# The norm's factor behind the projection in two layers of a four-layer diffusion step

## The chip, the cores and the metric

One core of a Trainium2 chip runs the whole program. The metric is the time of one execution on the device in microseconds; runs of a kernel give a median. TensorE is PE, its weight loads PEld, VectorE DVE, ScalarE ACT, GpSimd POOL and SyncE (which starts most DMAs) SP.

## The reference, cut to what matters

```
for i in range(4):                  # 0 gqa, 1 diff, 2 mlstm, 3 gqa
    shift, scale, gate = split(silu(c) @ w_mod[i] + b_mod[i], 3)
    h = x * rsqrt(mean(x * x) + eps) * norm_g[i] * (1 + scale) + shift
    q, k, v, z = split(h @ w_in, ...)          # mlstm: x_m, z
    o = mixer(q, k, v)                         # attention or chunked scan
    x = x + gate * ((o * silu(z)) @ w_out)
y = rms_norm(x, final_norm_g)
```

There are 640 tokens of 1024 features: 128 context tokens (modulated by c_ctx) and 512 latent tokens (by c). Layer 1 is differential attention with 8 heads, layer 2 a bidirectional mLSTM with 4 heads and a branch of 2048. The keys and values of layers 0, 1, 3 and the final states of layer 2 are outputs too.

## The kernel before, in words

Everything is kept transposed: x is 8 panels of 128 features by 640 tokens. A product in full float32 is made of three passes in a shorter format: an operand is split in a rounded part (hh, yh, wh) and a remainder (hl, yl, wl), and PE computes wh·hh, wh·hl and wl·hh. POOL splits the weights (L1588 to L1592). The 640 tokens are worked in two halves of 320 (a PSUM bank holds 512); the first half holds the 128 context tokens and 192 latent ones, so a term that differs between the two comes in pieces of 128, 192 and 320.

A layer begins with `normalise` on DVE and `modulate` on ACT: when PE has summed the squares (`last_panel`, L1725), ACT takes the root, DVE the reciprocal (L2809), then for each half and panel DVE multiplies x by it (L2785, L2788), ACT adds the shift and rounds (L2338 to L2344) and DVE takes the remainder (L2798, L2801). Only then can PE project. In layer 1 `unit` computes one of the 8 half-units of a head (q, k, v, z by two halves, L1752) to a bank pair `pc`; in layer 2 `project` (L1669, L1678) and `gate_unit` (L802) do so.

The order on each engine is written out by hand. In layer 1, PE goes through 5 query tiles for each of 8 heads: scores of the next tile, turning of the probabilities (`turn_p`, L2138), and between them the projections of the next head, units 0 and 1 at tile 0, then 2 and 3, 4 and 5, 6, and 7 at tile 4. ACT's `evac` copies a unit from PSUM (tanh straight from PSUM for units 6 and 7, L2534), `token_major` copies the turned values and keys (L2556 to L2558); DVE's `cache_low` (L2831) takes the remainder of the cached keys, `combine` (L3050) subtracts the two probability maps. At tile 3 to 4, PE's turn waits for `cache_low`:

```
for n in range(NN):                       # PE, n = 5 * head + tile
    scores(n + 1)                         # at tile 0 behind cache_low
    turn_p(n)
    half_units(h + 1, *((0, 1), (2, 3), (4, 5), (6,), (7,))[qt])
    if qt == 3: token_major(h + 1)
```

The last projection of a layer adds to x panel by panel (`add_gated`, L3123) and DVE squares each for the next norm (`squared`, L3133, L3134); the last panel is done by halves (`last_gated`, L3149 to L3158). In layer 2 the remainders of y (`y_low`, L1381) come from panel 4 on.

Of the kernel before, what the change touches and what calls it, by code (L numbers as in the profile page):

```python
# [19 lines left out]
F32 = mybir.dt.float32  # L20
# [106 lines left out]
def build(nc, A, O, scratch):  # L127

    kinds = ["gqa", "diff", "mlstm", "gqa"]
    with ExitStack() as ctx:  # L130
# [8 lines left out]
        hh = sb("hh", [P, KT, T], F32R)  # L139
        low = ExitStack()  # L140
        hl = sb("hl", [P, KT, T], F32R, low)
        low.close()
        hlf = sb("hlf", [P, KT, T])
# [10 lines left out]
        cond = sb("cond", [P, 2 * KT])  # L154
# [53 lines left out]
        kh = sb("kh", [P, 2, T + PAST], F32R, df)  # L208
        kl = sb("kl", [P, 2, T + PAST], F32R, df)
# [9 lines left out]
        dstat = sb("dstat", [P, 2, 8], F32, df)  # L219
# [3 lines left out]
        dss = ht[:, 1, 3 * P:3 * P + 2 * QT].rearrange("p (a c b) -> p a c b", a=2, b=1)  # L223
        modrow = ht[:, 1, P:3 * P].rearrange("p (a c) -> p a c", a=2)
# [27 lines left out]
        flag = sb("flag", [P, 1], F32, ml)  # L252
        first = ExitStack()
# [14 lines left out]
        cx = sb("cx", [P, 2, VW], F32, second)  # L268
        second.close()
# [13 lines left out]
        def y_at(r, kt):  # L283

            if r == 0:
                return hlf[:, kt, :]
            return blocks(MH + 2 if kt < MB else MH)[:, kt % MB, 0:T]
# [50 lines left out]
        yb_full = [sem(f"yb_full{h}") for h in range(MH)]  # L338
# [51 lines left out]
        HALF = ((0, 0), (320, 512))  # L390
        NH, NU, NN = 8, 8, 8 * QT
# [78 lines left out]
        def mlstm_sp(sp, seen, whole, panel):  # L470
# [62 lines left out]
            for p in range(MH):  # L533
# [9 lines left out]
                if p == MH - 1:  # L543
                    sp.wait_ge(z_made, 8 * MH)
                    sp.wait_ge(y_spill, 16 * (MH - 1))
                    load_y(hlf[:, 0:4, :], 0)
                    load_y(hlf[:, 4:8, :], 1)
# [58 lines left out]
        def mlstm_pe(pe, seen, turn, buffer, project, last_panel):  # L606
# [29 lines left out]
            def head_a(h):  # L636
                if h == 0:
                    project(0, ready=h_ready, freed_by=xm_copied)
                project(1, freed_by=xm_copied)
# [12 lines left out]
                project(0, freed_by=xm_copied)  # L652
# [9 lines left out]
                project(1, freed_by=xm_copied)  # L662
                if h + 1 < MH:
                    project(0, freed_by=xm_copied)
# [129 lines left out]
            def gate_unit(p, blk, half):  # L794

                t, c = HALF[half]
# [3 lines left out]
                for kt in range(KT):  # L800
                    for n, (w, h) in enumerate(((wh, hh), (wh, hl), (wl, hh))):
                        ins = pe.matmul(pc[:, c:c + 320], w[:, blk % 2, kt, :], h[:, kt, t:t + 320],  # L802
# [109 lines left out]
        def mlstm_act(act, seen, turn, use):  # L912
            def head_a(h):
# [10 lines left out]
                for blk in range(MB):  # L924
                    b, _ = use(False)
                    act.wait_ge(*seen(proj_done[blk % 2]))
# [3 lines left out]
                    act.copy(xm_at(blk, 0, P), acc[b][:, AO:AO + P])  # L930
                    act.copy(xm_at(blk, P, T), acc[b][:, AO + P:AO + T]).then_inc(xm_copied, 1)
# [81 lines left out]
            def from_initial(p, s):  # L1013
# [5 lines left out]
                act.activation(rinv[:, 0:256], acc[b][:, 256:512], ACT.Copy, scale=tiny[:, s % 2, 3:4])  # L1019
                act.activation(rinv[:, 256:512], pt[:, 512 * b:512 * b + 256], ACT.Copy, scale=tiny[:, s % 2, 3:4]).then_inc(t1_ready, 1)  # L1020

            def gate(p, blk, half):

                t, c = HALF[half]
                act.wait_ge(*seen(unit_done[half]))
                act.activation(blocks(p)[:, blk, t:t + 320], pc[:, c:c + 320], ACT.Silu).then_inc(z_made, 1)  # L1026
# [30 lines left out]
            def y_high(r, kt):  # L1057
# [3 lines left out]
                act.copy((hh, yh)[r][:, kt, :], y_at(r, kt)).then_inc(yhi_ready, 1)  # L1061
# [82 lines left out]
        def mlstm_dve(dve, seen, turn, use, step, add_gated, squared, last_gated):  # L1144
# [21 lines left out]
            dve.wait_ge(m_in, 16 * 10)  # L1166
# [7 lines left out]
            def head_a(h):  # L1174
                if h == 0:
                    bds(0)
                for blk in range(MB):
                    use(False)
# [31 lines left out]
            for s in range(2):  # L1210
                seen(proj_done[s], 2 * MH)
# [106 lines left out]
            def num(p, s):  # L1318
# [19 lines left out]
                else:  # L1338
                    r, rw = weight_of(p, s, d, tau, hi[:, 256:257], far[:, 256:257])
                    if d == 0:  # L1340
                        dve.wait_ge(t1_ready, 4 * p + s + 1)
                        scaled(ha, lo[:, 0:256], r, rinv[:, 0:256])
                        ins = scaled(hb, hi[:, 0:256], r, rinv[:, 256:512])
# [19 lines left out]

# [1896 lines left out]
```

## Time and profile before

| | |
|---|---|
| median of 3 runs | 2144.94 us (2139.01 to 2149.54) |
| profiled execution | 2146.69 us, span 2144.9 us, mean granted clock 0.965 |
| PE busy | 2011.4 us (94%) |
| DVE, ACT, POOL busy | 1128.4 (53%), 813.4 (38%), 654.9 (31%) us |
| layer 0 gqa, 1 diff, 2 mlstm, 3 gqa | until about 445, 915, 1746, 2090 us |

The profile gives, for each stretch, how long each engine is busy and at what clock PE was allowed to run; for each wait, the line that waited and the one that released it. PE is nearly always at work, so a reader looks at the places where it isn't, and at what could make more of them.

### The profile page before, as it was taken

The numbers are of one execution on the slowest core, as the hardware profiler recorded it, in microseconds if no ns is written. First come the engines' busy times: TensorE is split into PE (matmuls) and PEld (weight loads), VectorE is DVE, ScalarE is ACT, GpSimd is POOL, SyncE is SP. The second block draws the span as 40 slices with busy tenths as digits, with TensorE's granted clock in tenths as the row PEclk, the third lists the DMA queues.
The fourth block names the chain that finished last, engine by engine and source line by source line (L and its number), as shares of the span: only waits on it lengthen the run. The fifth ranks groups of instructions, "written<-read, shape, count | busy, mean of one in ns | idle before, by whom it ended". The sixth has DMA issues, their size and how long they took to land.

```text
span 2144.9 us, 35884 instructions
## 1 busy us (share of the span) xinstructions
PE 2011.4 (94%) x14312; PEld 1748.9 (82%) x14312; DVE 1128.4 (53%) x2376; ACT 813.4 (38%) x1853; POOL 654.9 (31%) x884
## 2 busy tenths in 40 slices
PE   6999999989999997979989999999998989999997
PEld 4788888879999996969957868688788978888887
DVE  5476675664555554486544223252153365777764
ACT  5455564334444444031141232213221034565542
POOL 1333232543344322445410111101213644233232
PEclk8999999989999998989999999999999989999999
DMA  9212213422322223134222433324245222011111
GB/s 337 65 44 81 63 41 90 129 62 77 87 78 84 72 64 111 50 54 150 97 64 74 113 106 102 108 75 123 74 143 95 71 68 63 4 52 52 42 40 50
DMA packets 301811, 180.00 MB, mean 84 GB/s; under 512 B 59589, under 2 KB 276942, under 8 KB 301646
## 3 DMA queue, kind: packets, MB, share of 16 engines
q1 hardware_dynamic: 283908, 158.13, 25.5%
q10 hardware_dynamic: 17738, 19.59, 3.4%
q8 instruction: 114, 1.87, 0.4%
q14 instruction: 51, 0.42, 0.1%
HBM read 153.25 MB, written 24.43 MB: 83 GB/s over the span
## 4 chain that ended last, share of the span: by engine, by line
PE 79%; DVE 8%; ACT 7%; DMA 2%; issue 2%; SPq 1%; ACTq 1%; DVEq 0%
PE pc L1752 21%; PE acc L1678 13%; PE acc L747 6%; PE acc L1874 4%; PE acc L1863 4%; PE acc L737 3%; PE pc L802 3%; PE pt L1885 3%; PE pt L747 3%; PE acc L2130 2%; PE acc L2118 2%; DMA out_mlstm_n<-amat 1%; PE pc L1777 1%; PE acc L1706 1%; PE pt L2138 1%
## 5 line engine op out<-in xcount | busy, mean ns | idle before, releaser
L1588 POOL TENSOR_TENSOR idle<-eps 128x1 f32<-128x1 f32 x146 | 42.1, 289 | 1424.4 <-PE pc L802 291.3
L1592 POOL TENSOR_TENSOR wl<-raw,wh 128x256 fp32r<-128x256 f32 x584 | 470.0, 835 | 11.7
L1752 PE MATMUL pc<-hh,wh 128*128 128x320 f32 x1152 | 380.5, 330 | 16.0 <-DVE hl L2798 8.0
L1752 PE MATMUL pc<-hh,wl 128*128 128x320 f32 x1152 | 362.6, 315 | 0.0
L1752 PE MATMUL pc<-hl,wh 128*128 128x320 f32 x1152 | 362.6, 315 | 0.0
L1752 PEld LDWEIGHTS pc<-hh,wh 128*128 128x128 f32 x1152 | 222.0, 193 | 27.6 <-issue 15.7
L1752 PEld LDWEIGHTS pc<-hl,wh 128*128 128x128 f32 x1152 | 223.4, 194 | 0.2 <-issue 0.2
L1752 PEld LDWEIGHTS pc<-hh,wl 128*128 128x128 f32 x1152 | 222.3, 193 | 0.0
L1589 POOL CAST wh<-raw 128x1024 fp32r<-128x1024 f32 x146 | 152.1, 1042 | 0.1
L2405 ACT COPY ht<-pt 128x512 f32<-128x512 f32 (+1 forms) x160 | 76.0, 526 | 191.3 <-PE pt L1885 191.2
L2905 DVE TENSOR_REDUCE gst<-acc 128x1 f32<-128x640 f32 (+1 forms) x160 | 113.2, 708 | 3.1 <-PE acc L1863 2.8
L2895 DVE TENSOR_TENSOR gyt<-acc,gzs 128x128 f32<-128x128 f32 x80 | 23.1, 289 | 162.0 <-PE acc L1863 153.2
L3123 DVE SCALAR_TENSOR_TENSOR x<-acc,mod,x 128x128 f32<-128x128 f32 x72 | 36.3, 547 | 121.1 <-PE acc L1678 106.2
L1863 PE MATMUL acc<-gkk,gqf 64*128 64x320 f32 (+1 forms) x576 | 95.7, 446 | 4.7 <-ACT two L2396 4.7
L1874 PEld LDWEIGHTS acc<-ht,gvt 128*64 128x64 f32 x1344 | 71.9, 136 | 28.1 <-issue 22.4
L1874 PE MATMUL acc<-ht,gvt 128*64 128x128 f32 x1344 | 91.0, 278 | 3.8 <-ACT ht L2410 3.4
L1678 PE MATMUL acc<-hh,wh 128*128 128x320 f32 x368 | 86.6, 317 | 6.6 <-DVE bdt L1183 4.1
L1678 PE MATMUL acc<-hl,wh 128*128 128x320 f32 x368 | 85.0, 313 | 0.0
L1678 PE MATMUL acc<-hh,wl 128*128 128x320 f32 x368 | 84.9, 312 | 0.0
L802 PE MATMUL pc<-hh,wh 128*128 128x320 f32 x256 | 81.2, 317 | 1.5 <-ACT r L1026 0.7
L747 PE MATMUL acc<-mv,amat 128*128 128x256 f32 (+1 forms) x344 | 80.7, 380 | 0.0
L802 PE MATMUL pc<-hl,wh 128*128 128x320 f32 x256 | 79.1, 309 | 0.0
(412 smaller groups left out, 4479.1 us busy)
## 6 DMA issues: line engine op xcount, KB each, us to landing
raw<-in_w_mod SPq DMA_DIRECT2D x144, 256.0 KB, 3.4
raw<-in_gqa_w_in SPq DMA_DIRECT2D x80, 256.0 KB, 3.5
raw<-in_diff_w_in SPq DMA_DIRECT2D x64, 256.0 KB, 3.8
raw<-in_mlstm_w_in SPq DMA_DIRECT2D x64, 256.0 KB, 3.4
raw<-in_gqa_w_out SPq DMA_DIRECT2D x36, 256.0 KB, 3.3
praw<-in_w_mod SPq DMA_DIRECT2D x32, 256.0 KB, 9.5
out_mlstm_C<-amat ACTq DMA_DIRECT2D x16, 512.0 KB, 7.1
raw<-in_mlstm_w_out SPq DMA_DIRECT2D x32, 256.0 KB, 3.2
```

The costliest lines, as they stand in the source:

```text
L737: ins = pe.matmul(acc[b][:, 0:r[1] - r[0]], mk[:, kt, i * P:(i + 1) * P], mq[:, kt, r[0]:r[1]], start=kt == 0, stop=kt == 3)
L747: return pe.matmul(dst, lhsT, rhs, start=start, stop=stop, skip_group_check=True)
L802: ins = pe.matmul(pc[:, c:c + 320], w[:, blk % 2, kt, :], h[:, kt, t:t + 320], start=kt == 0 and n == 0, stop=kt == KT - 1 and n == 2)
L1589: pool.tensor_copy(wh[:, s], raw[:, r]).then_inc(pool_step, 1)
L1592: ins = pool.tensor_tensor(wl[:, s, k:k + 2], raw[:, r, k:k + 2], wh[:, s, k:k + 2].bitcast(F32), ALU.subtract)
L1678: ins = pe.matmul(acc[b][:, c:c + 320], w[:, s, kt, :], h[:, kt, t:t + 320], start=kt == 0 and n == 0, stop=kt == KT - 1 and n == 2)
L1752: ins = pe.matmul(pc[:, c:c + 320], w[:, sl, kt, :], h[:, kt, t:t + 320], start=kt == 0 and n == 0, stop=kt == KT - 1 and n == 2)
L1863: ins = pe.matmul(acc[j][:, o:o + c1 - c0], gqf[r, g % 2, blk, q], gkk[r, g % 2, c0:c1], start=True, stop=True)
L1874: ins = pe.matmul(acc[0][HD * j:HD * j + HD, 0:P], gvt[:, g % 2, t, :], ht[:, j, i * P:(i + 1) * P], start=i == 0, stop=t == tiles[-1], sk ...
L1885: ins = pe.transpose(pt[:, 512 * j + i * P:512 * j + (i + 1) * P], gee[n % 2][:, j, i * P:(i + 1) * P], ident)
L2405: act.copy(ht[:, j, 0:w], pt[:, 512 * j:512 * j + w]).then_inc(pts_dve, 1)
L2905: step(dve.tensor_reduce(gst[:, p, j:j + 1], acc[j][:, AO:AO + w], AX.X, ALU.max, negate=True))
```

## The change

In layers 1 and 2 the reciprocal root r is no longer part of what is projected. Since h·w = r·((x·amul)·w) + shift·w (amul is norm_g·(1+scale), r varies by token), x·amul is rounded by ACT (`rounded`) and its remainder taken by DVE (`u_low`) panel by panel during the previous layer's last projection. The shifts, one for each group of tokens, are two more columns of the same operand (hh and hl are T + 2 wide, the first half has 322 columns). Behind the projection DVE multiplies by r and ACT adds the projected shift as a bias: in layer 1 `evac` is now a step on DVE (out of PSUM, with a copy of the two columns) followed by one on ACT (bias in two or three pieces, then tanh or rounding); in layer 2 DVE multiplies in place in PSUM, then ACT copies or takes Silu with the bias. The second half's root and total of squares move behind the first unit of the layer (`second_root`, `totals_open`). In layer 2, DVE's y remainders start at panel 2 in place of 4; POOL no longer waits for the norm in layer 1; `m_begin` is signalled earlier; some scratch tiles move, and one Silu at the start goes.

```diff
-        hh = sb("hh", [P, KT, T], F32R)
+        hh = sb("hh", [P, KT, T + 2], F32R)
+        SHIFTED = ((0, 322, 0), (322, T + 2, 512))
+        TOKENS = ((0, 2), (320, 512))
+        PARTS = (((0, P, 0), (P, 320, 1)), ((320, T, 1),))
+        DEFERRED = (1, 2)
...
+                def high(kt, *parts):                      # ACT, rounded()
+                    for a0, a1, g in parts:
+                        ins = act.activation(hh[:, kt, 2 + a0:2 + a1], x[:, kt, a0:a1], ACT.Copy, scale=amul[:, kt, g:g + 1])
+                    ins.then_inc(ht_full, 1)
...
+            def u_low(layer, kt, *parts):                  # DVE
+                dve.wait_ge(*seen(ht_full))
+                for a0, a1, g in parts:
+                    ins = dve.scalar_tensor_tensor(out=hl[:, kt, 2 + a0:2 + a1], in0=x[:, kt, a0:a1], scalar=amul[:, kt, g:g + 1],
+                                                   in1=hh[:, kt, 2 + a0:2 + a1].bitcast(F32), op0=ALU.mult, op1=ALU.subtract)
...
                         squared(i, p)                      # DVE, last projection
+                        if layer + 1 in DEFERRED:
+                            if p == 0:
+                                shift_low(layer + 1)
+                            u_low(layer + 1, i, (0, P, 0), (P, T, 1))
-                last_gated(outs[-1][0], layer)
+                (last_rounded if layer + 1 in DEFERRED else last_gated)(outs[-1][0], layer)
...
+            def second_root():
+                dve.wait_ge(*seen(root_ready))
+                step(dve.reciprocal(rinv[:, 320:T], rinv[:, 320:T]))
...
                 def evac(u):                               # ACT, layer 1
-                    act.wait_ge(*seen(unit_done[half]))
...
-                        act.activation(zt[:, t:t + 320], src, ACT.Tanh, scale=0.5).then_inc(zt_ready, 1)
+                    act.wait_ge(*seen(c_free[half]))
+                    for a0, a1, g in PARTS[half]:
+                        act.activation(d[:, a0:a1], d[:, a0:a1], ACT.Identity, bias=bcol[:, kind, g:g + 1], scale=SM if kind == 0 else 1.0)\
+                            .then_inc(biased, 1)
+                    done = seen(biased, len(PARTS[half]))
...
+                        act.activation(zt[:, t:t + 320], zs[:, p, t:t + 320], ACT.Tanh, scale=0.5).then_inc(zt_ready, 1)
...
+                def evac(u):                               # DVE, layer 1
+                    dve.wait_ge(*seen(unit_done[half]))
+                    if half == 0:
+                        dve.tensor_scalar(bcol[:, kind, :], pc[:, 0:2], SM if kind == 0 else 1.0, None, ALU.mult)
+                    dve.tensor_tensor(d[:, t:t + 320], pc[:, c:c + 320], rinv[:, t:t + 320], ALU.mult).then_inc(c_free[half], 1)
...
                 for n in range(NN):                        # DVE, layer 1
-                    if qt == 4 and not last:
-                        gate(NU * (h + 1) + 6)
+                    if n and h + (qt > 0) < NH:
+                        evac(NU * (h + (qt > 0)) + (1, 3, 5, 6, 7)[(qt - 1) % QT])
...
+                    if qt < 3 and not last:
+                        evac(NU * (h + 1) + 2 * qt)
...
+-                    use(False)
+                    b, _ = use(False)                      # DVE, head_a of layer 2
+                    dve.wait_ge(*seen(proj_done[blk % 2]))
+                    dve.tensor_copy(mcol[:, blk % 2, :], acc[b][:, AO - 2:AO])
+                    dve.tensor_tensor(acc[b][:, AO:AO + T], acc[b][:, AO:AO + T], rinv[:, :], ALU.mult).then_inc(xr_full, 1)
...
+                half_units(0, 0)                           # PE, start of layer 1
+                totals_open.pop()(1)
+                half_units(0, 1, 2, 3, 4)
...
-                if i == 4:                                 # DVE, layer 2's last projection
+                if i == 2:
                     dve.wait_ge(m_stored, 32)
-                if i >= 4:
-                    for kt in BACKWARD[2 * (i - 4):2 * (i - 4) + 2]:
+                if i < 6:
+                    for kt in BACKWARD[2 * (i - 2):2 * (i - 2) + 2]:
                         y_low(1, kt)
```

DVE at the end of layer 0's projection, before (acc is a finished panel in PSUM, two the squares) and with the change:

```order
L3123 SCALAR_TENSOR_TENSOR x<-acc,mod,x 128x128 [waits proj_done2,dve_step]
L3123 SCALAR_TENSOR_TENSOR x<-acc,mod,x 128x512
L3133 TENSOR_TENSOR two<-x 128x640 [waits x_ready]
L3134 TENSOR_TENSOR two<-two 128x640 [waits dve_step]
L3123 SCALAR_TENSOR_TENSOR x<-acc,mod,x 128x128 [waits proj_done0,dve_step]
```

```order
L3264 SCALAR_TENSOR_TENSOR x<-acc,mod,x 128x128 [waits proj_done2]
L3264 SCALAR_TENSOR_TENSOR x<-acc,mod,x 128x512
L3274 TENSOR_TENSOR two<-x 128x640 [waits x_ready]
L3275 TENSOR_TENSOR two<-two 128x640 [waits dve_step]
L3286 SCALAR_TENSOR_TENSOR hl<-x,amul,hh 128x128 [waits ht_full,dve_step]
L3286 SCALAR_TENSOR_TENSOR hl<-x,amul,hh 128x512
L3264 SCALAR_TENSOR_TENSOR x<-acc,mod,x 128x128 [waits proj_done0]
```

Two operations, the remainder of the finished panel, now stand between a panel's squares and the next panel's addition.

ACT in a head of layer 1 from query tile 3 to 4, before and with the change (zt is the gate's tanh, pt what PE turned):

```order
L2577 ACTIVATE ht<-dosb 128x128 [waits act_step,o_ready]
L2534 ACTIVATE zt<-pc 128x320 [waits unit_done0]
L2556 COPY vt<-pt 128x640 [waits store_k,store_v,tm_full]
L2557 COPY dkp<-pt 128x128
L2558 CAST kh<-pt 128x128
```

```order
L2696 ACTIVATE ht<-dosb 128x128 [waits act_step,o_ready]
L2641 ACTIVATE zs<-zs,ht 128x128 [waits c_free0]
L2641 ACTIVATE zs<-zs,ht 128x192
L2653 ACTIVATE zt<-zs 128x320 [waits biased]
L2675 COPY vt<-pt 128x640 [waits store_k,store_v,tm_full]
L2676 COPY dkp<-pt 128x128
L2677 CAST kh<-pt 128x128
```

The tanh, and the copies behind it, now stand behind two bias pieces that wait for DVE (c_free0) and no longer for PE alone.

DVE in the same stretch, before and with the change (kl is the remainder of the cached keys, dcomb the combined probabilities):

```order
L3045 RECIPROCAL dstat<-dstat 128x2 [waits ex_ready]
L3046 SCALAR_TENSOR_TENSOR dstat<-dstat,lamt 128x1 [waits dve_step]
L3050 SCALAR_TENSOR_TENSOR dcomb<-two,dstat 128x640 [waits pt_full,dve_step]
L2996 SCALAR_TENSOR_TENSOR zs<-zt,pc 128x320 [waits zt_ready]
L2831 TENSOR_TENSOR kl<-pt,kh 128x128 [waits tm_ready]
```

```order
L3175 RECIPROCAL ht<-ht 128x2 [waits ex_ready]
L3176 SCALAR_TENSOR_TENSOR ht<-ht,lamt 128x1 [waits dve_step]
L3180 SCALAR_TENSOR_TENSOR dcomb<-two,ht 128x640 [waits pt_full,dve_step]
L3119 TENSOR_SCALAR ht<-pc 128x2 [waits unit_done0]
L3120 TENSOR_TENSOR zs<-pc,rinv 128x320
L2953 TENSOR_TENSOR kl<-pt,kh 128x128 [waits tm_ready]
```

The multiplication of the gate's unit by r stands behind the combination of the probabilities and ahead of the remainder of the cached keys.

## Rows read from the trace of the kernel before

**Rows 1.** windows: stretch, us, busy of PE, PEld, DVE, ACT, POOL, clock, DMA, GB/s
```profile
422.00:445.00 23.00, 22.94 (x151) 21.91 (x149) 18.84 (x22) 0.02 (x1) 17.82 (x18) 1.00 0.27 78
445.00:468.00 23.00, 15.30 (x51) 12.39 (x52) 20.23 (x43) 15.48 (x36) 1.17 (x2) 0.63 0.10 30
495.00:769.00 274.00, 274.00 (x2167) 255.00 (x2165) 144.59 (x278) 124.64 (x330) 102.21 (x144) 1.00 0.28 79
915.00:945.00 30.00, 17.34 (x70) 14.18 (x69) 29.27 (x57) 16.45 (x37) 11.59 (x17) 0.72 0.49 61
```

**Rows 2.** PE's waits by line and releaser: total us, times, longest us
```profile
PE pc L1752 <- DVE hl L2798: 8.0, 4, 3.2
PE acc L1669 <- DVE hl L2801: 7.8, 2, 7.0
...
PE acc L1678 <- DVE bdt L1183: 4.1, 4, 2.0
...
PE acc L1678 <- DVE yl L1381: 3.3, 1, 3.3
...
PE acc L2040 <- DVE yl L2831: 2.6, 1, 2.6
```

**Rows 3.** timeline of DVE, end of layer 0: start, us, instruction
```profile
422.97 1.03 DVE L3133 TENSOR_TENSOR two<-x 128x640 f32<-128x640 f32 x1
...
436.27 1.01 DVE L3123 SCALAR_TENSOR_TENSOR x<-acc,mod,x 128x128 f32<-128x128 f32 x2
...
438.18 1.25 DVE L3134 TENSOR_TENSOR two<-two 128x640 f32<-128x640 f32 x1
...
445.54 2.15 DVE L2809 RECIPROCAL rinv<-rinv 128x320 f32<-128x320 f32 x1
```

**Rows 4.** timeline of PE, first units of layer 1 (end of unit 1)
```profile
467.57 0.31 PE L1752 MATMUL pc<-hl,wh 128*128 128x320 f32 x1
```

**Rows 5.** timeline of DVE, one head of layer 1, tiles 3 to 4
```profile
622.65 0.88 DVE L3050 SCALAR_TENSOR_TENSOR dcomb<-two,dstat 128x640 f32<-128x640 f32 x1
...
623.87 0.29 DVE L2831 TENSOR_TENSOR kl<-pt,kh 128x128 fp32r<-128x128 f32 x1
```

**Rows 6.** timeline of ACT, the same stretch
```profile
622.04 0.44 ACT L2534 ACTIVATE zt<-pc 128x320 f32<-128x320 f32 x1 [0.97 <-PE pc L1752]
622.81 0.69 ACT L2556 COPY vt<-pt 128x640 f32<-128x640 f32 x1 [0.33 <-PE pt L2158]
...
623.55 0.28 ACT L2558 CAST kh<-pt 128x128 fp32r<-128x128 f32 x1
```

**Rows 7.** timeline of PE, the same stretch
```profile
618.25 0.39 PE L1752 MATMUL pc<-hh,wh 128*128 128x320 f32 x1
...
621.85 0.71 PE L2156 MATMUL pt<-consts,vf 128*128 128x128 f32 x5
...
624.31 0.76 PE L2138 MATMUL pt<-consts,dcomb 128*128 128x128 f32 x5
```

**Rows 8.** timelines of ACT, POOL, then DVE, start of layer 2
```profile
928.13 0.75 ACT L2344 ACTIVATE hh<-two,mod 128x128 fp32r<-128x128 f32 x2 [0.23 <-DVE two L2788]
...
918.86 3.18 POOL L1592 TENSOR_TENSOR wl<-raw,wh 128x256 fp32r<-128x256 f32 x4
...
920.65 1.60 DVE L2788 SCALAR_TENSOR_TENSOR two<-x,amul,rinv 128x128 f32<-128x128 f32 x2
...
927.43 0.67 DVE L2788 SCALAR_TENSOR_TENSOR two<-x,amul,rinv 128x128 f32<-128x128 f32 x2
...
942.33 5.55 DVE L1149 TENSOR_TENSOR bd<-mc,wsm 128x128 f32<-128x128 f32 x12
```

**Rows 9.** windows of three us right behind three waits of PE
```profile
861.82:864.80 2.98, 2.98 (x15) 2.98 (x16) 1.77 (x3) 0.00 (x0) 1.61 (x3) 0.71 0.02 7
953.09:956.10 3.01, 3.01 (x20) 3.01 (x21) 2.94 (x4) 0.00 (x0) 1.72 (x3) 1.00 0.03 7
...
1686.08:1689.10 3.02, 3.02 (x11) 3.02 (x12) 0.00 (x0) 0.00 (x0) 1.91 (x3) 0.50 0.03 7
```

More of the change, by code:

```diff
@@ L1401, in mlstm_dve @@
                     bds(ORDER[p + 1])
+                else:
+                    for blk in range(MB):
+                        for half in range(2):
+                            gate(p, blk, half)
                 for s in range(NST):
@@ L1411, in mlstm_dve @@
                     out(0, 0, RING[(p, "o", 0)])
+                else:
+                    for blk in range(MB):
+                        for half in range(2 if blk < MB - 1 else 1):
+                            gate(p, blk, half)
                 gated(p)
@@ L2092, in diff_layer, with unit @@
                 seen.begin()
[L2094 to L2096 removed]
+                def unit(u):
+                    half = u % 2
+                    if half == 0:
                         panel_open()
[L2098 to L2099 removed]
+                    seen.back(pe, ("c", half))
+                    if u == 0:
+                        pe.wait_ge(*seen(h_ready, 2 * KT - 1))
+                    c0, c1, o = SHIFTED[half]
+                    for kt in range(KT):
+                        if u == 1 and kt == KT - 1:
+                            pe.wait_ge(*seen(h_ready))
+                        for n, (w, h) in enumerate(((wh, hh), (wh, hl), (wl, hh))):
+                            ins = pe.matmul(pc[:, o:o + c1 - c0], w[:, slot[0], kt, :], h[:, kt, c0:c1],
+                                            start=kt == 0 and n == 0, stop=kt == KT - 1 and n == 2)
+                    ins.then_inc(unit_done[half], 1)
+                    seen.lend(("c", half), c_free[half])
                 def mods_summed(*ms):
@@ L2643, in _ @@
                     gqa_layer(layer)
+                    for half in range(2):
+                        seen(c_free[half], 5 * GQ_KV)
                 else:
@@ L2647, in _ @@
                     diff_layer()
+                    for half in range(2):
+                        seen(unit_done[half], 4 * NH)
                 for s, panels in out_slots(kind, layer):
@@ L3096, in diff_layer @@
                         output(n - 1)
+                    if qt == 4 and not last:
+                        gate(NU * (h + 1) + 6)
+                    if qt == 0 and h:
+                        gate(NU * h + 7)
                     if qt == 1 and h:
@@ L3170, in _ @@
                     gqa_layer(layer)
+                    for half in range(2):
+                        seen(unit_done[half], 5 * GQ_KV)
                 else:
```

286 lines of the change are left out of this document (191 added, 95 removed).

## The prediction

> **What bounds the kernel now.** I read the busy shares first (PE 94%), then the waits of PE, then windows of equal kind, and last the timelines around each place that the edit touches. In the heads of layer 1 PE is busy for 274 of 274 us at a granted clock of 1.00, with DVE at 53% and ACT at 45% [rows 1]: there every microsecond that PE waits is added to the end. At a layer's boundary PE waits for the normalised x: while the first two units of layer 1 run, PE is busy for 15.30 of 23.00 us at a mean clock of 0.63, and the first 30 us of layer 2 show 17.34 busy at 0.72 [rows 1]. The waits behind it are those for hl, 8.0 us in four pieces at L1752, and up to 7.0 us at a time at L1669 [rows 2]. So the edit can win at two boundaries, and it can lose wherever it puts DVE or ACT work between PE's units.
>
> **Boundary 0 to 1.** The reciprocal of the first half starts at 445.54 [rows 3] and the second unit of layer 1 ends at 467.57 and 0.15, 467.7 [rows 4]: 22.2 us later. In the change the first unit needs only the last panel's split. The last panel's matmuls end about 1.3 before that reciprocal's start (sqrt and the sum lie between); from there two totals of 0.5 (my bound from two matmuls of 320) and two units of 3.6 each (618.25 to 621.85, [rows 7]) make 8.2, so unit 1 ends 6.9 behind the same mark. Gain 15.3.
>
> What it costs stands ahead of it. From 422.97 to 438.18 and 1.25, 439.4, DVE runs six pairs of squares and two additions with no pause [rows 3], and POOL splits weights for 17.82 of 23.00 us beside it [rows 1]. Five of the new subtractions for hl stand in that row before the squares that PE's last panel needs. The nearest rows: an addition of the same two pieces (128 and 512) beside POOL takes 1.01 [rows 3]; a pair of 128 and 192 takes 0.67 alone and 1.60 beside POOL's 3.18 us of subtractions [rows 8]. Five times 1.01 to 1.60 is 5.1 to 8.0; I take 6, nearer the row with the same shape. PE then waits twice, some 3.5 and 2.5, and what a wait of that size does to the clock stands in rows 9: behind 3.3 and 2.6 us [rows 2] the granted clock is 0.50 and 0.71 of full for the next 3 us, behind 2.0 us it stays 1.00 [rows 9]. At 0.50 half of 3.0 is lost, 1.5, at 0.71 some 0.9. I add 2.5 for both (0 to 3.0). Net **-6.8** (-10.2 to -4.3).
>
> **The heads of layer 1: the loss.** Take the step from query tile 3 to 4. PE ends unit 6 at 621.85 to 622.0 [rows 7]; tanh starts at 622.04 straight from PSUM, the token-major copies start at 622.81 and end at 623.83 [rows 6], cache_low on DVE starts at 623.87, 0.29 long [rows 5], and PE turns the probabilities at 624.31 [rows 7], just when its own matmuls allow it. Nothing is to spare. In the change ACT may not touch unit 6 before DVE has multiplied it, and DVE does that behind combine, which ends at 622.65 and 0.88, 623.53 [rows 5]. So: multiply and column copy 0.6, to 624.1; two bias pieces 0.75 (a pair of 128 and 192 in that form, [rows 8]), to 624.85; tanh 0.44 [rows 6], to 625.3; then token-major from 622.81 to 623.83, 1.02, to 626.35; cache_low 0.3; PE at 626.8. Before, PE had started at 624.31: **2.5 us per head**. Two smaller ones: at tile 0 tanh of unit 7 stands behind multiply and bias ahead of the rows of the modulation, about 0.35, and at tile 1 about 0.25, both bounded below by 0 and above by the 1.1 of multiply and bias together. 3.1 per head; the head loop prefetches the next head seven times: 21.7. The clock: three gaps of 2.0 to 3.3 show two falls [rows 9]; 2.5 is next to the 2.6 that lost 0.9 and short of the 3.3 that lost 1.5. I take 1.1 each, 8 (0 to 10.5). Together **+29.7** (15 to 36).
>
> By the Trainium skill (TensorE: Matmul & The Clock Gate, "What's actually happening") the clock falls only after at least one idle window of the monitor; by that alone stops this short need not cost clock, and the head term would be 21.7. The fall behind 2.6 us in rows 9 speaks against taking that for all of them.
>
> **Boundary 1 to 2.** PE waits up to 7.0 us there for hl [rows 2], and DVE is busy 29.27 of 30 [rows 1] because each of its pairs takes 1.60 rather than 0.67 beside POOL [rows 8]. In the change those pairs are gone from here; layer 1's own projection has room for them (DVE's addition and its two squares, some 1.0 to 1.25 each by rows 3, and one more pair, per panel of 48 matmuls of 0.147 us, 7.0). PE then waits for the first weight panel only: POOL's subtractions of 3.18 start at 918.86 [rows 8] and move up about 0.9, so PE starts near 921 instead of 923.8. The third projection, however, waits for a chain that starts with 5.55 us of block-diagonal building at 942.33 [rows 8] and ends PE's wait at 953.09 [rows 9], 10.8 long. Its inputs still arrive by DMA (share 0.49, [rows 1]), so I start it no sooner than 934.7 instead of 942.3, that is -7.6 to -7.9, and PE, then idle before it, loses 1.5 to 3 of clock. **-5.5** (-10 to -4).
>
> **Smaller terms.** In layer 2 the multiply on DVE and the bias form on ACT stand between projection and convolution (PE waits there at least once a head): 0.6 to 1.2 for each of four heads and one longer tail, **+4** (0 to 8). Its gate units have the same two steps before Silu: **+2.5** (0 to 5); most of it is behind PE's later units. The moved remainders of y take the 3.3 wait at L1678 [rows 2] and the 1.5 behind it [rows 9] away: **-5** (-3.3 to -5); their four extra subtractions fall in panels 2 to 5, where DVE has several us to spare. Two more columns in each of 64 first halves: 2/320 of 3.6 us [rows 7] times 64 is **+1.4**. Column shifts, the smaller scratch moves and the one Silu left out at the start have other work beside them: nothing; without that cover under 1.
>
> **Sum.** -6.8 + 29.7 - 5.5 + 4 + 2.5 - 5 + 1.4 = +20.3 on the profiled execution, 2146.69, gives 2167. That execution is 1.75 above the median of the three runs, 2144.94; against the median I say 2165.
>
> **Rivals.**
> (1) The head stall doesn't come: if tanh and the bias of unit 6 run while PE has other ready work, C falls to about 0 and what is left is -9.4: **2136**. For it speaks that only one of PE's steps (the turn with cache_low ahead) stands on it; against it that ACT's and DVE's rows are fixed by the order and PE's in-order queue has that turn next. It decides once the multiply comes over 2 us sooner than behind combine.
> (2) All is at its upper bounds: clock falls at every stop (32.2), subtractions at 1.60 and two falls (-4.3), layer 2 at 8 and 5, -4 and -3.3 for the gains, 1.4: +35, **2180**. The 0.50 in rows 9 speaks for it.
> (3) The stops cost no clock, by the mechanism of the 2.0 us gap in rows 9: 21.7 for the heads, +12.3 in all, **2157**. The page above would have it so.
> (4) The stop is half as long (bias and tanh overlap with the copies that follow): 11 to 12 in the heads with little clock, about +2, **2147**.
>
> **How the numbers follow.** A measurement of this kernel tells about 0.5%, 10.7 us, from no change: 2134.2 to 2155.7. The forecast has 0.36; rival 1 0.20 (0.12 of it below 2134, since its boundary gains may be larger, 0.08 within); rival 2 0.14; rival 3 0.16 (0.03 within); rival 4 0.14. Faster 0.12, same 0.08 + 0.03 + 0.14 = 0.25, slower 0.63. The range from 2138 to 2182 leaves out the larger part of rival 1 and the far end of rival 2; the forecast's own range is 2157 to 2175.
>
> **What would show it.** Waits of PE at the turn L2229 released by cache_low, seven of about 2.5, and a clock below 1.00 behind them; windows of the heads with PE at 94% instead of 100; units 0 and 1 of layer 1 in about 8 us at clock 1.00; PE waiting for x_ready and sq_full near 432 and 440; no wait of 3.3 us for yl in layer 2's projection. I am wrong if the heads' period stays 45.7, or if the subtractions at the end of layer 0 hide.

## The result, and the profile after

| | before | with the change |
|---|---|---|
| median | 2145.99 us (5 runs) | 2166.70 us (2159.75 to 2168.55, 5 runs) |
| ratio | | 1.0089, 95% interval 1.0067 to 1.0111 |
| profiled execution, span | 2146.69, 2144.9 us | 2168.55, 2166.7 us |
| PE busy | 2011.4 us (94%) | 2019.6 us (93%) |
| DVE, ACT, POOL busy | 53%, 38%, 31% | 1173.3 us (54%), 832.8 us (38%), 652.9 us (30%) |

The change makes the kernel slower by 0.7% to 1.1%. Between the two profiled executions lie 21.9 us, where the sum of the prediction had 20.3. The five runs of either kernel scatter by some 10 us, so an agreement to within 2 us says little by itself; the parts of the sum have to be looked at. The waits of PE in the changed kernel, by line and releaser (total us, times, longest us):

```profile
PE pt L2229 <- DVE kl L2953: 16.0, 7, 2.3
...
PE acc L694 <- ACT r L977: 8.2, 4, 4.9
...
PE acc L626 <- POOL wl L1664: 5.6, 1, 5.6
...
PE acc L1776 <- DVE x L3264: 4.9, 1, 4.9
PE acc L1895 <- ACT ht L2490: 4.8, 9, 1.6
...
PE acc L2120 <- DVE yl L2953: 2.6, 1, 2.6
```

The first row was not there before: seven waits at the turn of the probabilities, one for each head that is prefetched, 16.0 us in all. The waits for hl of rows 2 are gone at both boundaries that the change touches; in their place stand one wait of 5.6 us for the weights at the start of layer 2, two of 4.9 and 2.0 for additions at the end of layer 0, and one of 4.9 for ACT ahead of the block transposes in layer 2. Windows between the same places of the two programs, with the columns of [rows 1]: from layer 0's first total of squares to the end of layer 1's second unit, and from the squares' sum in layer 1's last projection to the third projection of layer 2. Before:

```profile
444.24:467.86 23.62, 15.86 (x55) 12.44 (x53) 20.78 (x44) 15.50 (x36) 1.03 (x2) 0.64 0.10 29
910.09:953.09 43.00, 28.32 (x143) 24.27 (x141) 38.54 (x71) 19.51 (x42) 17.01 (x23) 0.80 0.39 55
```

With the change, and with a window of the heads:

```profile
453.65:461.82 8.17, 8.17 (x55) 7.85 (x54) 7.19 (x7) 2.56 (x6) 4.10 (x6) 1.00 0.51 147
932.63:967.47 34.84, 24.42 (x143) 23.20 (x141) 21.71 (x38) 5.04 (x11) 18.16 (x25) 0.88 0.48 68
500.00:780.00 280.00, 264.51 (x2017) 245.69 (x2014) 158.68 (x330) 133.92 (x344) 97.57 (x136) 0.98 0.24 69
```

The first two units of layer 1 with their totals now take 8.17 us, all of it busy and at a clock of 1.00, where they took 23.62 with PE busy for 15.86 at 0.64. The start of layer 2 takes 34.84 us in place of 43.00. The heads have gone the other way, from 274 of 274 us at 1.00 to 264.51 of 280 at 0.98.

How far the changed kernel is behind at the same place in the program tells where the 21.9 us lie. Each mark is a start in PE's timeline, or an end where it says so, in the two profiled executions. Both begin layer 0's last projection at 407.7, so up to there nothing is gained or lost.

| place | before | change | behind by |
|---|---|---|---|
| end of layer 0's last panel (first total of squares) | 444.2 | 453.7 | +9.4 |
| end of layer 1's second unit | 467.9 | 461.8 | -6.0 |
| first turn of the probabilities in layer 1 | 495.1 | 490.0 | -5.1 |
| last turn | 843.2 | 868.1 | +24.9 |
| squares' sum in layer 1's last projection | 910.1 | 932.6 | +22.5 |
| first projection of layer 2 | 923.8 | 943.5 | +19.7 |
| third projection of layer 2 | 953.1 | 967.5 | +14.4 |
| first gate sums behind layer 2's projections (L737, now L782) | 1103.4 | 1126.2 | +22.8 |
| layer 2's last projection begins in earnest (L1678, L1748) | 1640.3 | 1667.5 | +27.2 |
| squares' sum in it | 1740.7 | 1763.3 | +22.6 |
| end of the span | 2144.9 | 2166.7 | +21.8 |

The head of layer 1 that ends near 630, first DVE, then ACT, then PE:

```profile
626.08 0.88 DVE L3180 SCALAR_TENSOR_TENSOR dcomb<-two,ht 128x640 f32<-128x640 f32 x1
...
626.95 0.48 DVE L3120 TENSOR_TENSOR zs<-pc,rinv 128x320 f32<-128x320 f32 x1
629.66 0.29 DVE L2953 TENSOR_TENSOR kl<-pt,kh 128x128 fp32r<-128x128 f32 x1 [2.23 <-ACT kh L2677]
```

```profile
627.46 0.75 ACT L2641 ACTIVATE zs<-zs,ht 128x128 f32<-128x128 f32 x2 [2.98 <-DVE zs L3120]
628.24 0.47 ACT L2653 ACTIVATE zt<-zs 128x320 f32<-128x320 f32 x1
628.62 0.67 ACT L2675 COPY vt<-pt 128x640 f32<-128x640 f32 x1
...
629.34 0.28 ACT L2677 CAST kh<-pt 128x128 fp32r<-128x128 f32 x1
```

```profile
625.28 0.71 PE L2247 MATMUL pt<-consts,vf 128*128 128x128 f32 x5
...
630.09 0.74 PE L2229 MATMUL pt<-consts,dcomb 128*128 128x128 f32 x5 [2.28 <-DVE kl L2953]
```

This is the chain that the prediction wrote down, in the same order. DVE's combination ends at 626.96 and the multiplication of the gate's unit at 627.43; ACT's bias starts at 627.46 (it had stood idle for 2.98 us), tanh follows, then the copies until 629.62; DVE takes the remainder of the cached keys at 629.66, and PE turns at 630.09 after 2.28 us of nothing. In [rows 5 to 7] the same four ended without a gap on PE. The turn waits for them because it writes to the PSUM tile pt, which ACT's copies and DVE's remainder have to read first.

The clock behind the seven stops, and behind the stop of 4.87 us in layer 2 (windows of three us, the columns of [rows 1]):

```profile
530.77:533.77 3.00, 3.00 (x22) 3.00 (x23) 1.93 (x6) 1.87 (x4) 0.00 (x0) 1.00 0.16 44
579.72:582.72 3.00, 3.00 (x15) 3.00 (x16) 1.93 (x6) 1.87 (x4) 0.00 (x0) 0.59 0.15 44
630.09:633.09 3.00, 3.00 (x17) 3.00 (x18) 1.92 (x6) 1.86 (x4) 0.00 (x0) 0.73 0.19 49
680.47:683.47 3.00, 3.00 (x22) 3.00 (x23) 1.93 (x6) 1.87 (x4) 0.00 (x0) 1.00 0.18 49
729.42:732.42 3.00, 3.00 (x16) 3.00 (x17) 1.92 (x6) 1.87 (x4) 0.00 (x0) 0.67 0.17 49
779.82:782.82 3.00, 3.00 (x22) 3.00 (x23) 1.92 (x6) 1.87 (x4) 0.00 (x0) 1.00 0.16 46
828.77:831.77 3.00, 3.00 (x15) 3.00 (x16) 1.92 (x6) 1.86 (x4) 0.00 (x0) 0.61 0.16 44
967.40:970.40 3.00, 3.00 (x13) 3.00 (x13) 2.48 (x4) 1.56 (x3) 0.00 (x0) 0.50 0.60 175
```

Behind four of the seven stops of 2.28 us PE runs at 0.59 to 0.73 of full speed, behind three at 1.00, though all are of one length and have the same work around them. In the second trace of the same kernel (the change again, below) it is again four of seven, and not the same four. By the Trainium skill (TensorE: Matmul & The Clock Gate, "What's actually happening") the clock goes down after at least one idle window, and as the prediction read it, stops this short need not cost any. Behind four of seven it did go down, so the measurement decides. What each of the four costs shows in windows of twelve us around them:

```profile
576.00:588.00 12.00, 9.72 (x76) 8.94 (x76) 4.93 (x14) 6.13 (x18) 0.00 (x0) 0.86 0.04 11
825.00:837.00 12.00, 9.72 (x77) 8.94 (x77) 4.98 (x14) 6.14 (x18) 0.00 (x0) 0.86 0.04 12
```

At a mean of 0.86 some 1.7 of the 12 us are lost. The windows around the other two (626 to 638 and 726 to 738) show 0.86 too, so the clock takes 6.7 us behind the seven stops.

The end of layer 0, DVE and then PE:

```profile
431.68 2.38 DVE L3286 SCALAR_TENSOR_TENSOR hl<-x,amul,hh 128x128 fp32r<-128x128 f32 x2
...
440.50 1.83 DVE L3286 SCALAR_TENSOR_TENSOR hl<-x,amul,hh 128x128 fp32r<-128x128 f32 x2
442.25 1.00 DVE L3264 SCALAR_TENSOR_TENSOR x<-acc,mod,x 128x128 f32<-128x128 f32 x2
```

```profile
420.55 0.57 PE L2149 MATMUL acc<-yh,wh 128*128 128x320 f32 x2 [2.02 <-DVE x L3264]
...
443.30 0.64 PE L1776 MATMUL acc<-yh,wh 128*128 128x320 f32 x1 [4.88 <-DVE x L3264]
```

A remainder pair takes 2.38 and 1.83 us here beside POOL (the others 1.01 to 2.02). PE waits twice for the additions behind them, 2.02 and 4.88 us. The clock behind the second wait, in the columns of [rows 1], is at half:

```profile
443.30:446.30 3.00, 3.00 (x11) 3.00 (x12) 2.93 (x5) 0.99 (x2) 0.29 (x1) 0.50 0.00 0
```

### The profile page after: what moved, and what is told of

The parts are those of the page before. It is cut to its first block, busy times and chain, and to the rows that moved or that the text cites. A ratio compares the mean times of both kernels' runs of the same rounds, so it can differ in the third digit from the quotient of the medians.

```text
span 2166.7 us, 36038 instructions
## 1 busy us (share of the span) xinstructions
PE 2019.6 (93%) x14312; PEld 1761.3 (81%) x14312; DVE 1173.3 (54%) x2508; ACT 832.8 (38%) x1888; POOL 652.9 (30%) x884
## 3 DMA queue, kind: packets, MB, share of 16 engines
q1 hardware_dynamic: 283908, 158.13, 24.9%
## 4 chain that ended last, share of the span: by engine, by line
PE 76%; DVE 10%; ACT 7%; issue 3%; DMA 2%; SPq 1%; ACTq 1%; POOL 0%; DVEq 0%; POOLq 0%
PE pc L1832 11%; PE pc L2187 9%; PE acc L1748 7%; PE acc L792 6%; PE acc L626 5%; PE acc L1954 4%; PE acc L1943 4%; PE pc L847 3%; PE acc L782 3%; PE pt L1965 3%; PE pt L792 3%; PE acc L2209 2%; PE acc L2221 1%; PE pc L1857 1%; DMA out_mlstm_n<-amat 1%
## 5 line engine op out<-in xcount | busy, mean ns | idle before, releaser
L1664 POOL TENSOR_TENSOR wl<-raw,wh 128x256 fp32r<-128x256 f32 x584 | 467.9, 831 | 11.7
L1832 PE MATMUL pc<-hh,wh 128*128 128x320 f32 x640 | 215.2, 336 | 10.0 <-DVE hl L2919 5.2
L1832 PE MATMUL pc<-hh,wl 128*128 128x320 f32 x640 | 202.5, 316 | 0.0
L1832 PE MATMUL pc<-hl,wh 128*128 128x320 f32 x640 | 202.5, 316 | 0.0
L2187 PE MATMUL pc<-hh,wh 128*128 128x320 f32 (+1 forms) x512 | 165.6, 323 | 0.0
L2187 PE MATMUL pc<-hl,wh 128*128 128x320 f32 (+1 forms) x512 | 161.5, 315 | 0.0
L2187 PE MATMUL pc<-hh,wl 128*128 128x320 f32 (+1 forms) x512 | 161.3, 315 | 0.0
L1832 PEld LDWEIGHTS pc<-hh,wh 128*128 128x128 f32 x640 | 124.0, 194 | 18.6 <-issue 7.7
L1954 PEld LDWEIGHTS acc<-ht,gvt 128*64 128x64 f32 x1344 | 71.9, 136 | 27.7 <-issue 22.5
```

Of the source, the lines that this page charges most:

```text
L1664: ins = pool.tensor_tensor(wl[:, s, k:k + 2], raw[:, r, k:k + 2], wh[:, s, k:k + 2].bitcast(F32), ALU.subtract)
L1832: ins = pe.matmul(pc[:, c:c + 320], w[:, sl, kt, :], h[:, kt, t:t + 320], start=kt == 0 and n == 0, stop=kt == KT - 1 and n == 2)
L1954: ins = pe.matmul(acc[0][HD * j:HD * j + HD, 0:P], gvt[:, g % 2, t, :], ht[:, j, i * P:(i + 1) * P], start=i == 0, stop=t == tiles[-1], sk ...
L2187: ins = pe.matmul(pc[:, o:o + c1 - c0], w[:, slot[0], kt, :], h[:, kt, c0:c1], start=kt == 0 and n == 0, stop=kt == KT - 1 and n == 2)
```

## The experiments

All kernels were run beside the kernel before on the same chip, and each ratio is against it. The kernel before itself had a median of 2143.7 to 2152.4 us in these comparisons, so ratios are compared, not times.

### The change again

The changed kernel, unaltered, on the chip of two experiments below (the rows of the modulation first, and the start of layer 2).

> The changed kernel as it is, on the same chip and beside the same runs of the kernel before as the two that follow: a ratio near 1.009, the measure for what the others take away.

Ratio 1.0080 (1.0066 to 1.0095), 2161.64 against 2143.70 us. The same seven waits of 16.0 us are there, and 4.88 us ahead of the block transposes. From the first turn to the last it takes 376.8 us (488.8 to 865.6), where the first trace of the change had 378.1.

### Copies ahead of unit 6

```diff
                         before = (qt - 1) % QT
+                        if before == 3 and not last:
+                            token_major(h + 1)
                         if h + (qt > 0) < NH:
                             evac(NU * (h + (qt > 0)) + (1, 3, 5, 6, 7)[before])
...
-                            mod_rows(modrow, 20, 21) if last else token_major(h + 1)
+                            mod_rows(modrow, 20, 21) if last else None
```

> The changed kernel, with ACT's token-major copies of the next head ahead of unit 6's bias and tanh. Theory (the copies and the remainder of the cached keys come late because they stand behind bias and tanh): the seven waits of 2.28 us at the turn go to 0.3 or less, the granted clock in the heads goes back to 1.00, a head takes 46 to 46.5 us instead of 49 to 50.4; 16 us of waits and some 9 of clock less, so about 2142 us (2138 to 2151). Rival (DVE's multiply and ACT's bias hold the PSUM banks longer, and the turn is only where it shows): another wait of 2 us or so appears at the next unit, the time stays within 5 us of 2166.7.

Ratio 1.0021 (1.0005 to 1.0038), against 1.0080 and 1.0089 of the change: 12 to 15 us less, about half of the 25 that were expected. The waits at the turn are gone and the clock of the heads is 1.00, as the theory had it. DVE multiplies unit 6 at the same place as in the change (1.67 us behind the start of PE's L2247 in both traces), so its PSUM bank is held as long as there, and the stop is gone all the same: the hold on that bank was not its cause. PE, then DVE, one head:

```profile
573.47 0.71 PE L2247 MATMUL pt<-consts,vf 128*128 128x128 f32 x5
```

```profile
575.14 0.48 DVE L3122 TENSOR_TENSOR zs<-pc,rinv 128x320 f32<-128x320 f32 x1
```

But the rival's other wait has come up, of 1.11 us a head and at L1895. PE's timeline and the window of the heads:

```profile
583.30 0.38 PE L1895 MATMUL acc<-sels,ht 128*128 128x2 f32 x2 [1.11 <-ACT ht L2490]
```

```profile
500.00:780.00 280.00, 271.66 (x2109) 251.89 (x2110) 164.51 (x347) 141.32 (x364) 99.89 (x140) 1.00 0.26 74
```

L1895 needs ACT's copy of the modulation's rows, which stands behind bias and tanh of unit 7: the waiting copy was the next one in the same queue. From the first turn to the last it takes 362.8 us (489.7 to 852.5), where the change takes 378.1 (490.0 to 868.1) and the kernel before 348.1 (495.1 to 843.2).

### Multiplication ahead of the combination

```diff
-                    if n and h + (qt > 0) < NH:
+                    if n and h + (qt > 0) < NH and qt != 4:
                         evac(NU * (h + (qt > 0)) + (1, 3, 5, 6, 7)[(qt - 1) % QT])
...
                         rope(h + 1, 1)
+                        evac(NU * (h + 1) + 6)
                     if n + 1 < NN:
                         combine(n + 1)
```

> The changed kernel, with DVE's multiplication of unit 6 ahead of the combination of the probabilities instead of behind it. Theory: ACT starts bias and tanh about 0.9 us earlier, so the seven waits shrink from 2.28 to about 1.4 us: 6 us of waits less, and if a shorter wait leaves the clock alone up to 9 more: 2152 to 2161 us. Rival (banks are what counts): the same waits of 2.28, within 3 us of 2166.7, or slower since the combination comes 0.6 later.

Ratio 1.0015 (0.9999 to 1.0031). Only the order of two operations on DVE is changed. The multiplication starts 0.42 us behind PE's L2247, in place of 1.67, and the stop shrinks by the same 1.25 us, to 1.03; behind all seven the clock stays at 1.00:

```profile
577.76 0.74 PE L2229 MATMUL pt<-consts,dcomb 128*128 128x128 f32 x5 [1.03 <-DVE kl L2953]
```

```profile
577.76:580.76 3.00, 3.00 (x22) 3.00 (x23) 1.92 (x6) 1.87 (x4) 0.00 (x0) 1.00 0.16 44
673.18:676.18 3.00, 3.00 (x22) 3.00 (x23) 1.93 (x6) 1.87 (x4) 0.00 (x0) 1.00 0.19 49
```

So the chain by DVE, ACT, DVE sets the wait, by as much as the order gives it. The same edit also frees the unit's bank 1.25 us sooner, so alone it would not put the rival of the banks out; the copies' run above does. From the first turn to the last it takes 360.9 us (490.6 to 851.5), 17.2 less than the change. The stops are 8.8 of it (7.2 in all, from 16.0). The other 8.4 agree with the clock: 6.7 that the change loses behind its stops, and 1.6 in the last head, where nothing is prefetched and neither kernel has such a stop. There the change has a mean clock of 0.74 in 26 us (838 to 864) and this run 0.80 in 26 (822 to 848).

### Rows of the modulation first

```diff
+                        if before == 0:
+                            mod_rows(modrow, *((16, 17) if last else (2 + 2 * h,)))
+                        if before == 4:
+                            mod_rows(modrow, 1 + 2 * h)
                         if h + (qt > 0) < NH:
                             evac(NU * (h + (qt > 0)) + (1, 3, 5, 6, 7)[before])
-                        if before == 0:
-                            mod_rows(modrow, *((16, 17) if last else (2 + 2 * h,)))
...
-                        if before == 4:
-                            mod_rows(modrow, 1 + 2 * h)
```

It holds the copies' edit too.

> The changed kernel with the token-major copies first, and the copy of the modulation's rows ahead of the bias and tanh of unit 7 and of unit 1. Theory (what was left in the heads with the copies first is the 1.1 us wait at L1895 for these rows, and 0.3 at the next tile): both go, a head takes 46.2 to 46.5 us instead of 47.8, some 9 us less than with the copies first, 20 to 24 less than the change: 0.996 to 1.000 of the kernel before. Rival (ACT has too much to do in tiles 4 and 0, and the wait moves to the probabilities' copy): a head stays at 47.5 or more, ratio 1.002.

Ratio 0.9975 (0.9963 to 0.9987), 2138.92 us: 22.7 us below the change on the same chip, and below the kernel before. The window of the heads is full again:

```profile
500.00:780.00 280.00, 280.00 (x2194) 260.70 (x2193) 172.36 (x355) 147.28 (x377) 107.59 (x151) 1.00 0.27 79
```

From the first turn to the last it takes 350.3 us (490.3 to 840.6), where the change took 378.1 and the kernel before 348.1. Moving two kinds of copies in ACT's order, with no work added or taken away, gives back 27.8 of the 30.0 us that the heads had lost.

### Remainders late

```diff
-                            u_low(layer + 1, i, (0, P, 0), (P, T, 1))
+                            if layer == 0 and p:
+                                later.append(i)
+                            else:
+                                u_low(layer + 1, i, (0, P, 0), (P, T, 1))
...
+                while later:                       # in last_rounded, behind the first half's squares
+                    u_low(layer + 1, later.pop(0), (0, P, 0), (P, T, 1))
                 u_low(layer + 1, KT - 1, *PARTS[0])
```

> The changed kernel, with six of the new remainders at the end of layer 0's projection taken behind all squares and behind the last panel's first half. Theory (these remainders, 1.4 to 2.4 us each beside POOL, make PE wait 4.88 us for an addition): that wait goes, the squares' wait goes, the last panel ends near 444.5 instead of 453.7; PE then waits 2 to 4 us for the last remainders ahead of layer 1's first unit; together 4 to 7 us less, about 2161 us. Rival (DVE has the same work in the same stretch, so the wait only moves): within 2 us of 2166.7.

Ratio 1.0085 (1.0066 to 1.0104): no gain. The theory was right on the first wait and wrong on the sum; the rival holds:

```profile
449.77 0.70 PE L1798 MATMUL acc<-two,consts 128*128 128x320 f32 x2
455.99 0.61 PE L2187 MATMUL pc<-hh,wh 128*128 128x322 f32 x1 [5.52 <-DVE hl L3286]
```

The last panel ends at 449.77, 3.9 us sooner than in the change, and then PE waits 5.52 us for the last remainder, so the first unit starts at 455.99 instead of 453.94. (Layer 0's last projection begins 1.7 us later in this execution, at 409.4 against 407.7; counted from there the panel is 5.6 us sooner and the first unit 0.3 later.) DVE has six pairs of over a microsecond to do beside squares, additions and POOL; where they stand decides only where PE waits for them.

### Block builds ahead of the second reciprocal

```diff
-            second_root()
             dve.wait_ge(m_begin, 1)
...
             dve.wait_ge(*seen(m_ones))
+            dve.wait_ge(m_in, 16 * 10)
+            bds(0)
+            second_root()
...
-                    if h == 0 and blk == 0:
-                        dve.wait_ge(m_in, 16 * 10)
-                        bds(0)
```

> The changed kernel, with the clearing of buffers and the first head's 12 block-diagonal builds (5.5 us) ahead of the second half's reciprocal at the start of layer 2, where DVE sat idle for 9.4 us. Theory (the wait of 4.87 us ahead of the block transposes is DVE's chain of reciprocal, multiply, builds and convolution): it goes to under 1 us, and the 1.2 GHz behind it with it: 5 to 8 us less, about 2160 us. Rival (the small inputs of layer 2 land only near 955, so the builds can't be earlier): the reciprocal then waits for the loads, the time stays at 2165 to 2170.

Ratio 1.0098 (1.0079 to 1.0116): no gain, the rival holds. DVE waited 11.75 us for the loads, and the reciprocal waited behind them:

```profile
957.17 2.52 DVE L1198 TENSOR_TENSOR bd<-mc,wsm 128x128 f32<-128x128 f32 x12 [11.75 <-DMA m<-in_state_mlstm_m]
```

The loads had landed 10.8 us behind PE's start in layer 2 (946.41); with the loads started where they are, no order on DVE can start the builds sooner.

### The y remainders alone

The kernel before with `if i == 4` and `i >= 4` made `i == 2` and `i < 6`, as in the change.

> The kernel before, with one part of the change alone: y's remainders in layer 2's last projection start at panel 2 instead of 4. Theory: the wait of 3.3 us for yl at L1678 and the 1.2 GHz behind it go: 4.5 us less than before, about 2141 us, a ratio of 0.998. Rival (DVE's additions are put behind the remainders and panels wait instead): within 1 us of before.

Ratio 0.9958 (0.9941 to 0.9974). It is a gain, and a larger one than the 0.998 that was expected. No wait for yl at L1678 is left in its profile. What makes the medians differ by some 9 us, more than the 3.3 of wait and some 1.5 of clock, isn't settled: between the two last marks of layer 2 its trace shows 3.7 us less than the kernel before (1640.6 to 1737.3) and the change's trace 4.6 less (from +27.2 to +22.6), and the two profiled executions differ by 3.2.

### Three edits together

Copies first, remainders late and block builds early.

> The changed kernel with three edits together: token-major copies first, late remainders at the end of layer 0, early block builds in layer 2. Theory: the gains add, 24 + 5 + 6, so about 2132 us, 0.6% under the kernel before. Rival (only the copies matter): 2142 to 2147, level with before.

Ratio 1.0029 (1.0012 to 1.0045), no better than the copies alone: the rival, that only the copies matter. The waits of 1.1 us a head are there, and ahead of the block transposes PE waits 4.37 us, where it waits 2.09 with the copies alone.

### The start of layer 2

The version with the rows first, in which ACT gives the signal `m_begin` (on which POOL's split and SP's loads wait) ahead of the root, and DVE clears its buffers ahead of the second reciprocal.

```diff
                 act.wait_ge(*full)
+                if kinds[layer] == "mlstm":
+                    seen.back(act, "vtm0")
+                    seen.back(act, "kp")
+                    act.copy(flag[:, :], eps[:, 0:1]).then_inc(m_begin, 1)
...
-                            act.copy(flag[:, :], eps[:, 0:1]).then_inc(m_begin, 1)
...
+            dve.wait_ge(*seen(m_ones))
+            second_root()
```

> The same as with the rows first, and at the start of layer 2 the signal to load and split is given before the root instead of behind it, the buffers are cleared before the second reciprocal. Theory: the weight split starts 0.9 us sooner, so the wait of 5.6 us at L626 shrinks to 4.7, and the wait of 4.9 us ahead of the block transposes by 1: 1 to 4 us less with the clock. Rival (the loads still end when they did, counted from PE's start): under 1 us.

Ratio 0.9960 (0.9946 to 0.9974), 2134.89 against 2143.70 us. PE's two waits there are 4.75 and 1.86 us:

```profile
917.86 0.64 PE L626 MATMUL acc<-hh,wh 128*128 128x322 f32 x1 [4.75 <-POOL wl L1664]
...
936.96 0.66 PE L694 MATMUL acc<-consts,bd 128*128 128x128 f32 x4 [1.86 <-ACT r L977]
```

The first shrank by 0.8 as expected. That the second is 1.86 rather than 4.87 is not this edit's doing: it was 2.08 with the rows first alone (the reason is in the last section), so here the edit took 0.2 and not the 1 that was expected. Whether this version is faster than the one with the rows first can't be told, since the intervals overlap. Both are faster than the kernel before, but the y remainders alone, in the kernel before, gave 0.9958: by the ratios, no run shows that moving the norm's factor gains anything beyond them.

## Why the prediction was right

Its terms, in the order in which it put them, against the marks in the profile:

| term | predicted | measured |
|---|---|---|
| boundary 0 to 1, with what it costs ahead | -6.8 | -6.0 at the second unit's end (+9.4, then -15.4) |
| heads of layer 1 | +29.7 | +30.0 between the first turn and the last |
| of it stops at the turn | 17.5 | 16.0 (7 of 2.28) |
| of it smaller waits | 4.2 | 2.4 (7 of 0.34) |
| of it the clock | 8 | 6.7 (four falls of some 1.7) |
| of it what is left with both moves (350.3 less 348.1) | in part in the +1.4 | 2.2 |
| layer 1's own projection | 0 | -2.4 |
| boundary 1 to 2 | -5.5 | -8.1 (+22.5 to +14.4) |
| layer 2, projections and gates | +4 and +2.5 | +8.4 and +4.4 (in the second trace +3.9 and +2.1) |
| y's remainders | -5 | -4.6 |

The four parts of the heads make 27.3 of the 30.0; the traces do not tell the other 2.7 apart. One mark of the prediction is 0.15 us early: the matmul of [rows 4] is the last but one of the unit, which ends at 467.86.

**The step that decided** was the chain at the turn, and it came out link by link: 0.6 for the multiplication, 0.75 for the bias, then tanh and the copies, 2.5 us forecast and 2.28 measured. That it was this chain is shown by two runs that only move an operation in a queue: the stop went to 1.03 when DVE multiplied 1.25 us sooner, and to nothing when ACT copied first. The second of them leaves the hold on the unit's PSUM bank as it was, which rules that bank out. That nearly all of the heads' loss hung on the place of these two kinds of copies is shown by the version with both moves, whose heads take 2.2 us more than those of the kernel before, over all eight. Which of the stops would cost clock the prediction did not say: its 8 us (1.1 for each) came near 6.7 as an average over four falls of 1.7 and three of nothing.

**Where sizes were off.** At the end of layer 0 the price of a remainder pair was taken as 1.2 from rows of 1.01 and 1.60; it measured 1.01 to 2.38, so the last panel came 9.4 late and not 8.5 (6 and 2.5). PE's two waits were forecast at 3.5 and 2.5 and were 2.02 and 4.88, with a fall of the clock behind the second alone. The prediction took the row of the same shape, but that row reads one operand from PSUM, and both inputs of the remainder lie in SBUF. By the Trainium skill (SBUF — State Buffer, "Who interferes with whom") a DVE instruction with two SBUF inputs contends with a GpSimd instruction that reads SBUF; the trace agrees, 2.38 beside POOL's subtractions and 1.01 without them (the last two pairs). The upper end should have been taken from the pair with two SBUF inputs in [rows 8], 1.60 beside POOL against 0.67 alone, and for 640 columns in place of 320: 1.01 times 1.60 over 0.67 is 2.4.

In layer 2 the two terms for multiply and bias were 6.5 together and measured 12.8 in the first trace of the change, but 6.0 in the second (behind by 12.6, 16.5 and 18.6 us at the marks of the third projection, the gate sums and the last projection). So the terms were about right, and the larger number belongs to that one execution. The stretch from the third projection to the gate sums, before, with the change, and with the change again:

```profile
953.09:1103.43 150.34, 147.07 (x1033) 133.18 (x1033) 83.36 (x121) 36.88 (x76) 68.36 (x87) 0.98 0.31 104
```

```profile
967.47:1126.22 158.75, 153.12 (x1035) 138.96 (x1033) 93.81 (x150) 41.16 (x79) 63.32 (x84) 0.94 0.30 99
```

```profile
965.60:1119.90 154.30, 148.67 (x1035) 135.39 (x1033) 93.89 (x150) 41.07 (x79) 63.40 (x84) 0.97 0.31 102
```

Of the 8.4 us, 6.0 are a longer busy PE at a lower clock (153.12 us at 0.94 against 147.07 at 0.98), and 2.4 are idle time. The second trace has the same number of matmuls and 0.97.

The prediction did not have the stop of 4.87 us ahead of the first transposes:

```profile
943.47 0.64 PE L626 MATMUL acc<-hh,wh 128*128 128x322 f32 x1 [5.55 <-POOL wl L1664]
...
966.70 1.12 PE L694 MATMUL acc<-consts,bd 128*128 128x128 f32 x4 [4.87 <-ACT r L977]
```

It lies ahead of the third projection and so within the boundary, whose gain of 8.1 us was larger than the 5.5 forecast in spite of it; with the rows first, where this wait is 2.08, the same stretch (907.3 to 938.2) gains 12.1. The clock of 0.50 behind the stop falls into the projections' stretch, where the prediction had priced such a fall at the boundary (1.5 to 3). PE started at 943.47, 6.3 us behind the last panel's end; the prediction's 921 against its last panel's end of 914.8 was 6.2.

That the sum came within 2 us of the measured difference is in part luck: the first trace's boundary and layer 2 together are 3.7 us above their terms, layer 1's own projection 2.4 below its own, and the second trace of the same kernel ends 8.6 us sooner than the first.

**What the change was worth** is thereby also told: in the first trace the boundaries and y's remainders gain about 19 us, as its plan has it, and the heads lose 30 because two kinds of copies on ACT that PE waits for stand behind operations that PE doesn't wait for. Layer 2 loses 6 to 13. With these copies moved the same change is 0.25% faster than the kernel before, which is no more than the y remainders bring alone (0.42%).

## What to carry to other kernels

When a copy out of PSUM turns into two steps on two engines, look in the second engine's queue for what stands behind it and who waits for that: here 2.28 us of PE for each head came from copies that had nothing to do with the split step. Moving one kind of copy ahead brought up the next wait in the same queue (1.11 us a head); moving both kinds gave back 27.8 of 30.0 us. A short stop of PE can cost more than its length, since it may take the clock along (here 1.7 us behind four of seven stops of 2.28, nothing behind seven of 1.03); price both, and look at a second trace before you explain a few us by the clock. Moving work within an engine that has hardly any idle time in the stretch may move the wait and no more, as in the run with the late remainders.

## What was not expected of the hardware

Twelve small builds on DVE (`bd`, two inputs in SBUF) took either 5.5 or 2.5 us with the same program text around them, according to when POOL's next split began. In the changed kernel, DVE and then POOL:

```profile
954.97 5.52 DVE L1198 TENSOR_TENSOR bd<-mc,wsm 128x128 f32<-128x128 f32 x12
```

```profile
955.49 0.22 POOL L1660 TENSOR_TENSOR idle<-eps 128x1 f32<-128x1 f32 x1 [8.08 <-DMA raw<-in_mlstm_w_in]
```

With the rows first:

```profile
928.86 2.50 DVE L1198 TENSOR_TENSOR bd<-mc,wsm 128x128 f32<-128x128 f32 x12
```

```profile
930.38 1.04 POOL L1660 TENSOR_TENSOR idle<-eps 128x1 f32<-128x1 f32 x1 [8.23 <-DMA raw<-in_mlstm_w_in]
```

In the first, POOL's short marker operation takes 0.22 us at 955.49, half a microsecond into the builds, the split goes ahead, and DVE takes 3.0 us longer; in the second the marker comes 1.5 us in and takes 1.04 us, and DVE has its 2.5. All eleven traces of this case fall into these two kinds: in four the marker comes 0.3 to 0.5 us into the builds and they take 5.5 us, in seven it comes 1.5 to 2.3 us in and they take 2.5. The longer builds make PE's wait at the transposes 4.87 instead of 2.08 us: in the run with the remainders late, whose program for layer 2 is the change's, the builds took 2.50 and the wait 2.08. What decides which of the two gets through was not tried; the landing of the weights' load, on which POOL waited for 8.08 and 8.23 us, sets the moment.
